# Where the raw queries and the gate of each later chunk are prepared: inside the attention loop, or in the V lead ahead of it

## What was changed

For every chunk from the third on, `open_raw`, `shape_raw`, `turn_q` and `move_raw` move into the V lead: on VectorE `open_raw` stands after routing and `shape_raw` after the last copy ahead of the turned indices, on ScalarE they stand between sel columns 48, 52 and 60, on TensorE `turn_q` stands ahead of V slot 58. `IN_LOOP` goes from (5, 8, 11, 8) to (2, 5, 8, 8). The second chunk's `turn_q` moves up within TensorE's program in the same place.

```diff
+RAW_AT, SHAPE_AT, RAW_TURN = 48, 52, 58
-IN_LOOP = (5, 8, 11, 8)
+IN_LOOP = (2, 5, 8, 8)
...
 (ScalarE, lead)
-                columns(c, 16, LEAD)
+                lead_columns(c, 16)
+            def lead_columns(c, lo):
+                if c + 2 < NX:
+                    columns(c, lo, RAW_AT)
+                    open_raw(c + 2)
+                    columns(c, RAW_AT, SHAPE_AT)
+                    shape_raw(c + 2)
+                    columns(c, SHAPE_AT, LEAD)
+                    move_raw(c + 2)
+                else:
+                    columns(c, lo, LEAD)
...
-            columns(0, 0, LEAD)
+            lead_columns(0, 0)
             gates(1)
-            open_raw(2)
             for k in range(NX - 2):
...
                 cols(0)
-                shape_raw(k + 2)
-                move_raw(k + 2)
                 attention(k + 2, cols, none)
                 post(k + 2, cols)
                 cols(SLOTS)
                 lead(k + 1, 2 * k + 6)
                 gates(k + 2)
-                if k + 3 < NX:
-                    open_raw(k + 3)
...
 (VectorE)
             route(1, lambda: None)
+            open_raw(2)
+            shape_raw(2)
             turn_indices(1)
-            open_raw(2)
             for k in range(NX - 2):
                 fill = filler(k + 1)
                 fill(2)
                 gates(k + 1)
-                shape_raw(k + 2)
                 attention(k + 2, fill, IN_LOOP)
...
                 route(k + 2, lambda: variance(k + 1, 52, "ffn_sq", "ffn_var"))
+                if k + 3 < NX:
+                    open_raw(k + 3)
                 finish(k)
                 copy(xm_cur, xm_next)
                 copy(xm_next, xm_new)
                 dve.sem_inc(S["xm_moved"], 1)
+                if k + 3 < NX:
+                    shape_raw(k + 3)
                 turn_indices(k + 2)
-                if k + 3 < NX:
-                    open_raw(k + 3)
...
 (TensorE)
             def attention(n, fill, behind):
-                turn_q(n, q_rot, 3)
                 scores(n, 0)
...
+            def lead_end(c):
+                v_slots(c, TURN, RAW_TURN)
+                if c + 2 < NX:
+                    turn_q(c + 2, q_rot, 3)
+                v_slots(c, RAW_TURN, LEAD)
...
             late_raw(4)
+            turn_q(1, q_rot, 3)
...
-            v_slots(0, TURN, LEAD)
+            lead_end(0)
...
-                v_slots(k + 1, TURN, LEAD)
+                lead_end(k + 1)
```

## What the kernel has to compute

```python
qx = axial_rope(rmsnorm(split_heads(qx, N_Q_HEADS), q_norm_g[l]), row, col)
attn_x = latent_attention(group_q(qx), k_all, v_all)
lru_x = yl * jax.nn.gelu(zx)
mix_x = jnp.concatenate([attn_x, lru_x], axis=-1) @ w_out[l]
x_mid = x + g1 * rmsnorm(mix_x, g_post_mix[l])
hx2 = modulate(rmsnorm(x_mid, g_pre_ffn[l]), sh2, sc2)
# peer(hx2), in chunks of 128 tokens; idx: 128 rows for each token
act = jax.nn.gelu(jnp.einsum('nhkd,nd->nhk', u[idx], xc))
ffn_x = jnp.einsum('nhk,nhkd->nd', g * act, v[idx])
x = x_mid + g2 * rmsnorm(ffn_x, g_post_ffn[l])
```

## Baseline

| | |
|---|---|
| Time, median of 3 runs | 3138.64 us (3135.89 to 3139.92) |
| The profiled execution's own time | 3135.77 us |
| Its span | 3133.9 us |
| Busy: PE, DVE, POOL, ACT | 79%, 68%, 67%, 26% |
| DMA mean rate over the span | 371 GB/s |
| Gathers U, V (POOL) | 1024 of 955 ns, 1024 of 944 ns |
| DVE dot product (L1528) | 1024 of 1219 ns |

### Profiler output for the unedited kernel

How to read it: one execution, slowest core, us unless ns; L and a number is a source line. 1 busy time by engine, 2 the same in 40 slices (tenths; PEclk the granted TensorE clock), 3 DMA queues, 4 the chain that set the end, 5 groups by cost and what they waited for, 6 DMA issues and landing times.

```text
span 3133.9 us, 29161 instructions
## 1 busy us (share of the span) xinstructions
PE 2489.1 (79%) x9190; PEld 1100.3 (35%) x9190; DVE 2133.2 (68%) x4677; ACT 816.9 (26%) x1848; POOL 2092.3 (67%) x2167
## 2 busy tenths in 40 slices
PE   7978988797788768887789778977898778744598
PEld 4844566333332233323232333233332333211122
DVE  4777587967777677767766777767676777666500
ACT  2367122132212221222223222232122212200122
POOL 5930035666777677767777677767776777777775
PEclk9988988798889888988899798988898889966799
DMA  9632378999999999999999999999999999999998
GB/s 333 194 135 88 116 273 315 419 373 369 419 419 412 366 419 418 419 374 408 417 420 414 372 417 419 419 376 417 418 419 373 419 417 419 419 420 420 419 419 352
DMA packets 335937, 1163.76 MB, mean 371 GB/s; under 512 B 40485, under 2 KB 51365, under 8 KB 333608
## 3 DMA queue, kind: packets, MB, share of 16 engines
q0 software_dynamic: 297792, 1084.36, 85.9%
q1 hardware_dynamic: 37994, 77.54, 7.0%
HBM read 1148.13 MB, written 13.63 MB: 371 GB/s over the span
## 4 chain that ended last, share of the span: by engine, by line
PE 31%; POOL 25%; DMA 19%; DVE 12%; issue 9%; ACT 3%; SPq 0%; DVEq 0%; ACTq 0%; POOLq 0%
POOL arena L607 25%; PE psum L2032 15%; DMA arena<-in_u,idx_u 12%; DVE arena L1528 7%; DMA arena<-in_v,arena 7%; PE psum L1965 3%; PE psum L1852 3%; PE psum L1742 2%; PE psum L1899 1%; PE psum L1894 1%; DVE small L1362 1%; PE psum L1679 1%; PE psum L1872 1%; DMA wbig<-in_w_mod 1%; PE psum L1881 1%
## 5 line engine op out<-in xcount | busy, mean ns | idle before, releaser
L1528 DVE CUSTOM_DVE_ANT_0 arena<-arena,psum 128x1024 f32<-128x1024 f32 x1024 | 1223.3, 1219 | 448.7 <-DMA arena<-in_u,idx_u 435.0
L2032 PE MATMUL psum<-arena 128*32 128x512 f32 x4096 | 1246.9, 700 | 209.2 <-DMA arena<-in_v,arena 201.6
L607 POOL DMA_INDIRECT arena<-in_u,idx_u x1024 | 978.1, 955 | 512.3 <-issue 224.7
L607 POOL DMA_INDIRECT arena<-in_v,arena x1024 | 966.7, 944 | 334.8 <-issue 264.4
L2032 PEld LDWEIGHTS psum<-arena 128*32 128x32 f32 x4096 | 352.5, 121 | 1031.4 <-issue 895.3
L936 ACT ACTIVATE arena<-arena 128x32 f32<-128x32 f32 x1024 | 303.4, 318 | 1163.8 <-PE psum L2032 1161.8
L1872 PE MATMUL psum<-ident,arena 128*128 128x128 f32 x560 | 118.7, 337 | 163.2 <-DVE arena L1371 117.9
L1965 PE MATMUL psum<-wbig,arena 128*128 128x512 f32 x512 | 230.4, 604 | 1.1 <-ACT arena L898 1.1
L1852 PE MATMUL psum<-kT,arena 64*128 64x512 f32 (+1 forms) x384 | 186.0, 626 | 53.0 <-ACT arena L813 40.8
L860 ACT ACTIVATE arena<-psum 128x512 f32<-128x512 f32 x168 | 88.3, 525 | 337.6 <-PE psum L1872 337.1
L1881 PE MATMUL psum<-arena,v 128*64 128x128 f32 x1120 | 147.1, 291 | 26.5 <-ACT arena L860 26.5
(11 more groups left out here) (264 smaller groups left out, 2183.9 us busy)
## 6 DMA issues: line engine op xcount, KB each, us to landing
arena<-in_u,idx_u POOLq DMA_INDIRECT x1024, 7.0
arena<-in_v,arena POOLq DMA_INDIRECT x1024, 7.8
arena<-in_w_mod POOLq DMA_DIRECT2D x20, 512.0 KB, 4.3
wbig<-in_wq SPq DMA_DIRECT2D x1, 7168.0 KB, 22.2
arena<-in_w_mod SPq DMA_DIRECT2D x12, 512.0 KB, 4.7
arena<-in_xin SPq DMA_DIRECT2D x5, 1024.0 KB, 9.5
arena<-in_w_mod SPq DMA_DIRECT2D x2, 2048.0 KB, 10.6
wbig<-in_w_mod SPq DMA_DIRECT2D x2, 2048.0 KB, 20.5
```

The lines of the kernel that those rows point to most:

```text
L607: pool.indirect_dma_start(ring[:, r, :], None, t[table], bass.IndirectOffsetOnAxis(idx[:, j:j + 1], 0)).then_inc(got[r], 16)
L1528: V.tensor_tensor_reduce(ring[:, r, :], ring[:, r, :], hx_cur, 1.0, 0.0, ALU.mult, ALU.add, act_[:, j:j + 1]).then_inc(S["u_used"], 1)
L2032: ins = M(bank(4 + b)[QP * q:QP * q + QP, :], lhsT=sel[:, j % SELS, :], rhs=ring[:, r, 512 * b:512 * b + 512], start=(i == 0), stop=(i == ...
```

## A guess before measuring

Transfers near 419 GB/s were taken to bound the kernel from the first U gathers on. Of about 53 us lost in six mixed stretches, 44 come back, leaving one to two us a stretch: 3095 us, range 3080 to 3118.

## Measured

New time over old: 0.9874, so faster.

The kernel after takes 3098.59 us (median of 4 runs, 3094.53 to 3105.07), the kernel before 3139.07 us (4 runs): 40.5 us less, a ratio of 0.9874 with a 95% interval of [0.9862, 0.9886]. The profiled execution of after took 3099.57 us, its span is 3097.7 us.

A forecast was written before the change was run, and what follows sets the result against it.

The forecast's parts named there:

- What bounds the kernel: From the first U gathers on, transfers bound the kernel near 419 GB/s; time is only won where the rate falls.
- 53 us in all: Six mixed stretches with an attention: slices of 366 to 376 GB/s against 419 lose about 53 us together.
- The main cause: Attention start: query rotation between second and third dot product delays normalisation and V slots 60 to 63; rate drops to 70 GB/s.
- 17.5 us of idle time: VectorE's wait for the turned indices: the preparation fits into this hole, for nothing on VectorE.
- 1728 on its scale: First normalisation, at 1735.3 before: estimated near 1728, earlier by some three dot products of 1.22 us and the rotation's 5 us.
- three dot products fewer ahead of the normalisation: Start of the attention: first normalisation after five dot products instead of eight, each 1.22 us, as part of the gain.
- 44 us were forecast: Over the six mixed stretches, 44 us of the 53 come back, for about 3095 us.
- 1 to 2 us a stretch for the ring: In each mixed stretch the ring of U and V buffers nearly holds, leaving a remainder of one to two us.
- The strongest counter-case: Lead: TensorE's turn waits for VectorE and ScalarE, holding 10 us in six chunks against 8 won; about 3150 us; slower: 0.04.

## Review

### Why the prediction was right

The forecast was 3095 us, with a range of 3080 to 3118; 3098.6 us was measured. Point by point:

**What bounds the kernel.** It was said that transfers near 419 GB/s bound it and that time can be won only where the rate falls, once in each of six periods, 53 us in all. That held. The six periods move 815.8 MB; at 419.5 GB/s, read off the full slices, they would need 1945 us. They took 2005.7 us before (61 us of room) and 1963.4 after. GpSimd's issuing is a near rival as the limit: 512 KB each 1.243 us, its best pace in the traces, would be 422 GB/s. But before, the median time from a V gather's issue to its landing grew from 6.4 us (1840 to 1880 us) to 9.4 us (2000 to 2030 us), while GpSimd issued nearly without a wait: the gathers queued up, so the transfers were the slower of the two. The Trainium skill, "DMA: Bandwidth & Descriptors", section "Measured", states 425 GB/s for a load of 16 MB issued by GpSimd with the pair's other core idle; the 419 to 420 of the full slices here agree within 1.5%.

**The main cause.** The preparation of the queries lay behind the second dot product of the mixed stretch, so that VectorE's 5 us of rotation, then TensorE's turn, ScalarE's copy and the first scores all stood ahead of the first normalisation, and with it ahead of V slots 60 to 63. The ring of 11 filled up, GpSimd waited, and the transfers ran dry: 70 GB/s in the worst 5 us of the stretch shown, where 419 stand now. In the V lead VectorE had 17.5 us of idle time, and there the same work costs nothing that can be told: with the rotation of the queries and the gating of z left out there the kernel took 3096.5 us, which cannot be told from the 3098.6 of after. The first normalisation moved from 27.5 to 17.6 us behind the stretch's first U gather; the forecast had it at about 20 (1728 on its scale, where its own terms, 3.7 and 5 us ahead of 1735.3, give 1726.6, or 18.8).

**The share of the two parts was wrong in the prediction.** It took three dot products fewer ahead of the normalisation as part of the gain. In time they give nothing by themselves, and little on top of the move. The new order of the heads alone, with the preparation left where it was, took 3140.6 us against 3138.7 (ratio 1.0002 [0.9991, 1.0013]): VectorE then only waits 5.0 us for the scores. The move of the preparation alone, with the old order, took 3102.4 us (0.988 [0.9864, 0.9897]), not to be told from the whole change (3098.6). With the move made, the new order does bring the first normalisation from 20.8 to 17.6 us and GpSimd's remaining wait from 4.5 to 1.5 us, but of the 19.4 us that this saves in the starts of the six stretches 12.2 were lost again later in the periods.

**VectorE's work against its place.** With the arithmetic taken out in its old place the kernel took 3114.1 us, 24.8 us less than before. With the preparation moved and the same old order of the heads it took 3102.4, another 11.7 less. These fit the steps that in the old place still waited for VectorE's signal behind the second dot product: without the arithmetic GpSimd still waited 5.5 us for TensorE in the stretch shown. Putting only TensorE's turn and ScalarE's copy back to the start of the attention lost nothing (3096.0 us): TensorE then turned the queries straight behind its last V slots, without waiting for the signal. What had to move was VectorE's part, and with it the signal.

**The size.** 44 us were forecast, leaving 1 to 2 us a stretch for the ring. The six periods gave 42.3, the medians 40.5. That the total came so near is in part luck, as two misses offset each other. The start of the stretches gave more than the whole hole of 53 us (59.3 us in their first 32 gathers, with no remainder left to the ring), and 16.9 us went back in the later parts, a term that the sum did not hold: 12.2 in the V leads, which took 473.1 us after 460.9. Over the six periods GpSimd's idle time fell by 50.6 us and its gathers took 8.4 us longer (1468.92 us busy after, 1460.57 before), which makes the 42.3. The strongest counter-case named that place, with TensorE busy throughout and its turn ahead of slot 58, but at 10 us a chunk; it lost 2. In these leads GpSimd's gathers above 0.94 us cost 9.3 us more than before (12.9 against 3.6) and its waits for TensorE 2.8 more (12.3 against 9.5). The turn explains little (leads of 471.0 us with it put back), and neither does VectorE's rotation and gating (472.4 us without it). But the first part of VectorE's preparation, which forms the tanh argument of z in one operation of 0.69 us, stayed in the lead in every kernel with the move. Five of these six leads hold the preparation (the first chunk prepared there has its lead ahead of the periods), and in each of the five the gather that started beside this operation took 1.43 to 1.44 us, 2.5 us in all. With the move alone, in the old order, the leads took 466.2 us, so some of the 12.2 came only with the new order. Each of these sums is of one profile, and two kernels of the same time, before and the one with the order alone, differ by 2.4 us in it (460.9 and 463.3). This operation and ScalarE's squares, tanh and root, which also moved there, were not taken out alone, so what makes the rest of the 12 us is open.

**Why lost waits do not add up.** GpSimd issues a gather each 1.243 us at best, 318 us for the 256 of a period, and a period took 334 us before and 327 after. The transfers alone need 324 of it at 419.5 GB/s, an estimate from the bytes moved. So GpSimd, at its best pace, can make up some 6 us of waiting in a period, as long as transfers are queued meanwhile: with the preparation moved and the old order of the heads, 19.4 us more in the six starts came to 7 us more in the six periods.

### What to carry to other kernels

Where a gather ring bounds a kernel, look for the stretch in which the rate falls and follow it to the engine that keeps buffers unused; then ask what stands ahead of the *first* use of each kind of buffer, on every engine, signals included. Work that needs nothing from the stretch belongs in the idle time ahead of it, and the idle time of the engine that does it (here 17.5 us of waiting for TensorE) says whether it can be free there; what it does to its neighbours is to be measured, as the V leads here became 12.2 us longer. Shortening the work in place, or reordering what waits for it, gave part of that here (24.8 us of 40.5) or nothing.

### What the runs showed of the hardware that was not expected

The first scores of the attention are the same six matmuls in every kernel, but took 4.63 us where TensorE had waited 2.7 to 5.9 us shortly ahead of them and 2.41 us where it had come to them from other matmuls with at most 0.7 us between. In all six stretches it was 4.63 us before and 2.41 after. Before, it had been idle for 5.9 us for VectorE's signal, and 4.63 us were taken; below are the rows of TensorE's timeline of before, then those of after, then windows around the scores of before and of after, with the granted clock third from the end.

```profile
1723.62 1.12 PE L1721 MATMUL psum<-ident,arena 128*128 128x128 f32 x4 [5.89 <-DVEq L1180]
1725.42 4.63 PE L1852 MATMUL psum<-kT,arena 64*128 64x512 f32 x6 [0.69 <-ACT arena L837]
```

```profile
1699.96 2.41 PE L1862 MATMUL psum<-kT,arena 64*128 64x512 f32 x6
1705.76 4.63 PE L1862 MATMUL psum<-kT,arena 64*128 64x512 f32 x6 [3.38 <-ACT arena L814]
```

```profile
1725.00:1730.00 5.00, 4.58 (x6) 1.83 (x6) 3.59 (x7) 1.66 (x2) 2.63 (x3) 0.50 1.03 413
1730.00:1735.00 5.00, 1.78 (x3) 0.83 (x3) 4.87 (x7) 1.42 (x2) 1.69 (x3) 0.50 0.84 332
```

```profile
1700.00:1705.00 5.00, 2.38 (x8) 1.00 (x6) 4.85 (x10) 2.83 (x11) 3.76 (x4) 0.96 1.03 416
1705.00:1710.00 5.00, 4.24 (x6) 1.83 (x6) 4.96 (x11) 0.71 (x2) 4.00 (x4) 0.50 1.02 419
```

A granted clock of 0.50 is the lower of the two levels, 1.2 GHz. After, the first scores run straight behind the V slots of the lead at 2.4 GHz (0.96 over a window that holds them), and the second head's scores, behind a wait of 3.4 us, at the lower level. The late start of the scores in the kernel before thus held some 2.2 us (4.63 less 2.41) that are no more work, but the lower clock behind a wait. With the arithmetic left out in its old place the wait ahead was 2.7 us, and the scores took 4.63 us as well.

Gathers that started while VectorE ran one operation with two inputs in SBUF took longer at GpSimd. It is the operation on z named above; in each of the six V leads of after that hold it, the one ahead of the periods included, it began 0.06 to 0.07 us ahead of a gather, and that gather took 1.43 to 1.44 us instead of 0.94. One lead of after, VectorE and then GpSimd:

```profile
1673.62 0.69 DVE L1240 SCALAR_TENSOR_TENSOR arena<-arena 128x512 f32<-128x512 f32 x1
```

```profile
1672.45 0.94 POOL L608 DMA_INDIRECT arena<-in_v,arena  x1 [0.30 <-issue]
1673.69 1.44 POOL L608 DMA_INDIRECT arena<-in_v,arena  x1 [0.30 <-issue]
```

The gather still ended 0.8 us behind this operation; that the operation causes the longer gather was not tested by leaving it out.
